# Keeping the residual of a core's own tokens token-major in an encoder block

## The chip, the cores and the metric

The kernel is one launch on the 8 cores of a Trainium2 chip. The same program runs on each core; core c is given its own 64 of the 512 tokens, and the cores exchange nothing. Each engine of a core has its own instruction stream, and the streams wait for one another by semaphores. PE is the matmul engine (TensorE; PEld is its weight load), DVE is VectorE, ACT ScalarE, POOL GpSimd, and SP the engine that issues most of the transfers. The metric is the time of the slowest core in microseconds (us), the median of several runs.

## What is computed

One encoder block over 512 tokens of width 1024, all in float32; h is the residual:

```
h = x + 0.5 * SwiGLU_1(RMSNorm(x))                  # FFN 1, inner width 2816
p = RMSNorm(h) @ w_in -> q | k | v | fourier | gate_f | gate_a
y = sigmoid(gate_f) * (Fourier(f) @ W_fb) + sigmoid(gate_a) * (Attention(q, k, v) @ W_ab)
h = h + y @ W_out
h = h + CrossAttention(RMSNorm(h, g_cross), RMSNorm(mem)) @ w_co
h = h + 0.5 * SwiGLU_2(RMSNorm(h, g_ffn2))          # FFN 2, inner width 2816
out = RMSNorm(h, g_final)

rmsnorm(x, g) = x * rsqrt(mean(x * x) + 1e-6) * g
```

## The kernel before

**Stages.** FFN 1, and the keys and values, are computed for all 512 tokens on each core, since attention needs them. For this, activations lie feature-major: tile `h` holds 128 features on the partitions and 512 tokens along the row, eight times. Each float32 weight chunk is split by ACT (`w_hi`, L491) and DVE (`w_lo`, L795) and each product is three matmuls (L355 to L357). From the query on, only the core's own 64 tokens are needed. GpSimd copies them to `h_own` (L441), also feature-major: 8 tiles of 128 features x 64 tokens.

**Units.** The products of the own tokens come in units of 512 output columns (`UNITS`; `cq` has 256). In a unit the activations are the stationary operand and the raw weights move past them (`piece`, L1293). The result is token-major: the bank `ps_b[:, u % 2]` holds 64 tokens x columns 0 to 255 on partitions 0 to 63 (`LOW`) and the same tokens x columns 256 to 511 on partitions 64 to 127 (`HIGH`). To go on, ACT or DVE copies it to `unit_sb` (`unit_out`), PE turns it feature-major with two transposes (`combine`, L1315), and DVE takes it out of `ps_d`. The units come in the order q, gf, ga, yf, ya, out, cq, co (two each but for cq), ffn2_0 to ffn2_10, down2_0, down2_1. `out`, `co` and `down2` are the three pairs that are added to the residual.

**The residual before.** For these pairs `add_own` (DVE, L1084) adds the turned bank to `h_own`, `own_gain` multiplies by the next norm's gain into `scaled`, and `own_norm` (ACT, L726) squares into `own_sq`. The sum over the features crosses partitions, so PE makes it: `own_stat` multiplies the squares with a tile of ones, four matmuls for each half (L1546 in the cross and FFN 2 norms, L1543 in the last). `own_column` turns the sum into a factor for each token on one column with 64 partitions: DVE half_mean (L825), ACT reciprocal root (L731), three DVE steps (`refine`), and a copy to the other 64 partitions (L1102). The factor is applied when the next unit leaves its bank. The last norm works on a tile of 128 features x 64 tokens, scales all of `scaled` into `final_t` (two DVE instructions), and SP and ACT each store one half.

**What sets the order.** Every engine's program is written out by hand, in the order in which it stands. SP loads the weights in 105 chunks, most of 1 MB (128 partitions x 8 KB; L403). A chunk goes into a place of a ring of 6 that grows to 21 after FFN 1, and a load waits until the place's last user is done (`chunk_used` or what `SLOT_FREE` names). Other small transfers are issued by ACT (`gain`, `rope_cos`, `rope_sin`, one half of the output).

## Time and profile before

| | us |
|---|---|
| median of 3 runs (578.82, 579.06, 600.76) | 579.06 |
| the profiled execution | 576.95 |
| its span, slowest core (core 1) | 574.9 |
| spans of the eight cores | 571.2 to 574.9 |
| PE busy | 555.8 |
| PEld busy | 434.7 |
| DVE busy | 230.3 |
| ACT busy | 173.8 |
| POOL busy | 19.5 |

The span runs from the first to the last instruction of a core; the profiled execution took 2.05 us more than the span of its slowest core. Busy times are sums over the whole span. In the windows below, each engine has its busy time with the number of its instructions in brackets; the last three columns are TensorE's granted clock as a share of full speed, the mean busy share of the core's 16 DMA engines, and what they moved in GB/s. In the chain of waits each row starts where what it needed had ended. In a timeline the bracket at the end of a row is the idle time of the engine before it and what ended it. Where one matmul of float32 operands is meant, the trace shows two records.

### The profile page before, as it was taken

To read this page: it belongs to the slowest core of one execution; us is meant where nothing else is said; L and a number is where in the kernel's file an instruction comes from. 1 tells how busy PE (TensorE), PEld (TensorE's weight loads), DVE (VectorE), ACT (ScalarE), POOL (GpSimd) and SP (SyncE) were. 2 spreads that over 40 slices of the span, in tenths; PEclk is the share of its full clock that TensorE was granted. 3 is DMA by queue.
4 is the path that set the end of the run, shared out by engine and by line. 5 is a ranking of instruction groups with operands and counts; after the bars stand their busy time and mean duration, and the time that the engine had idled before them with its cause. 6 is when DMAs were issued, how large, how long until landed. Compare 5 with 4: busy or idle time off the path is not lost.

```text
span 574.9 us, 7179 instructions; the slowest of 8 cores (571.2 to 574.9 us)
## 1 busy us (share of the span) xinstructions
PE 555.8 (97%) x3097; PEld 434.7 (76%) x3097; DVE 230.3 (40%) x279; ACT 173.8 (30%) x221; POOL 19.5 (3%) x29
## 2 busy tenths in 40 slices
PE   4999999999999999999999999999999999899995
PEld 3878888888888888888888888877875667666653
DVE  4476542642533322542541545567642232221101
ACT  4464311311322111321221333343843612310010
POOL 0000000000000000000000000010006310000000
PEclk9999999999999999999999999999999999999999
DMA  7962421311333352331211234499999999999992
GB/s 209 298 257 74 145 75 55 109 56 56 109 127 101 121 178 78 110 110 46 77 61 47 91 120 146 154 313 336 351 307 335 262 339 345 335 324 344 318 339 84
DMA packets 18031, 105.54 MB, mean 184 GB/s; under 512 B 2256, under 2 KB 2768, under 8 KB 7760
## 3 DMA queue, kind: packets, MB, share of 16 engines
q1 hardware_dynamic: 17424, 104.41, 55.5%
q10 hardware_dynamic: 576, 0.68, 0.4%
q8 instruction: 24, 0.39, 0.3%
q14 instruction: 7, 0.06, 0.1%
HBM read 104.82 MB, written 0.26 MB: 183 GB/s over the span
## 4 chain that ended last, share of the span: by engine, by line
PE 85%; DMA 9%; DVE 2%; ACT 2%; SPq 1%; issue 0%; DVEq 0%; ACTq 0%
PE ps_b L1293 13%; PE ps_a L356 6%; PE ps_a L357 6%; PE ps_a L355 6%; DMA raw<-stream 6%; PE ps_b L356 6%; PE ps_b L357 6%; PE ps_b L355 6%; PE ps_c L355 4%; PE ps_c L356 4%; PE ps_d L356 4%; PE ps_c L357 4%; PE ps_d L357 4%; PE ps_d L355 4%; DMA h<-xT 3%; PE ps_a L1404 1%
## 5 line engine op out<-in xcount | busy, mean ns | idle before, releaser
L491 ACT ACTIVATE w_hi<-raw 128x2048 fp32r<-128x2048 f32 (+3 forms) x46 | 68.5, 1498 | 67.3 <-PE ps_d L357 33.5
L795 DVE TENSOR_TENSOR w_lo<-raw,w_hi 128x2048 fp32r<-128x2048 f32 (+3 forms) x46 | 81.2, 1775 | 16.3 <-ACT w_hi L491 16.3
L355 PE MATMUL ps_a<-x_parts,w_hi 128*128 128x512 f32 x176 | 69.7, 396 | 8.1 <-DVE x_parts L812 8.1
L357 PE MATMUL ps_a<-x_parts,w_lo 128*128 128x512 f32 x176 | 69.0, 392 | 0.0
L356 PE MATMUL ps_a<-x_parts,w_hi 128*128 128x512 f32 x176 | 69.0, 392 | 0.0
L355 PE MATMUL ps_b<-x_parts,w_hi 128*128 128x512 f32 x160 | 62.7, 392 | 0.0
L357 PE MATMUL ps_b<-x_parts,w_lo 128*128 128x512 f32 x160 | 62.7, 392 | 0.0
L356 PE MATMUL ps_b<-x_parts,w_hi 128*128 128x512 f32 x160 | 62.7, 392 | 0.0
L1293 PE MATMUL ps_b<-raw,scaled 128*64 128x256 f32 (+1 forms) x448 | 50.2, 375 | 0.5 <-DVE scaled L795 0.5
L355 PEld LDWEIGHTS ps_a<-x_parts,w_hi 128*128 128x128 f32 x176 | 33.4, 190 | 15.2 <-issue 8.3
L1293 PEld LDWEIGHTS ps_b<-raw,scaled 128*64 128x64 f32 x448 | 31.9, 137 | 14.6 <-issue 2.6
L795 DVE TENSOR_TENSOR up_t<-ps_b,row_factor 128x1024 f32<-128x1024 f32 x10 | 12.2, 1224 | 68.4 <-PE ps_b L357 68.4
L491 ACT ACTIVATE ff_hi<-up_t 128x1024 fp32r<-128x1024 f32 x11 | 11.7, 1063 | 91.8 <-DVE up_t L795 91.8
L356 PEld LDWEIGHTS ps_a<-x_parts,w_hi 128*128 128x128 f32 x176 | 33.5, 190 | 7.2 <-issue 0.2
L357 PEld LDWEIGHTS ps_a<-x_parts,w_lo 128*128 128x128 f32 x176 | 33.3, 189 | 7.0
L355 PEld LDWEIGHTS ps_b<-x_parts,w_hi 128*128 128x128 f32 x160 | 30.3, 189 | 6.4
L356 PEld LDWEIGHTS ps_b<-x_parts,w_hi 128*128 128x128 f32 x160 | 30.3, 189 | 6.4
L357 PEld LDWEIGHTS ps_b<-x_parts,w_lo 128*128 128x128 f32 x160 | 30.3, 189 | 6.3
L355 PE MATMUL ps_c<-ff_hi,w_hi 128*128 128x512 f32 x88 | 34.2, 389 | 0.0
L356 PE MATMUL ps_c<-ff_lo,w_hi 128*128 128x512 f32 x88 | 34.2, 389 | 0.0
L357 PE MATMUL ps_c<-ff_hi,w_lo 128*128 128x512 f32 x88 | 34.2, 389 | 0.0
L355 PE MATMUL ps_d<-ff_hi,w_hi 128*128 128x512 f32 x88 | 34.2, 389 | 0.0
(224 smaller groups left out, 753.4 us busy)
## 6 DMA issues: line engine op xcount, KB each, us to landing
raw<-stream SPq DMA_DIRECT2D x79, 1024.0 KB, 13.6
raw<-stream SPq DMA_DIRECT2D x8, 768.0 KB, 4.8
raw<-stream SPq DMA_DIRECT2D x8, 640.0 KB, 4.3
raw<-stream SPq DMA_DIRECT2D x8, 512.0 KB, 21.4
raw<-stream SPq DMA_DIRECT2D x8, 256.0 KB, 9.8
h<-xT SPq DMA_DIRECT2D x4, 512.0 KB, 9.8
mem<-memT SPq DMA_DIRECT2D x1, 1024.0 KB, 13.7
dft<-position_dft SPq DMA_DIRECT2D x1, 256.0 KB, 15.7
```

Source lines behind the costliest of these rows:

```text
L355: nc.tensor.matmul(out, a[0], b[0], start=start, stop=False)
L356: nc.tensor.matmul(out, a[0], b[1], start=False, stop=False)
L357: return nc.tensor.matmul(out, a[1], b[0], start=False, stop=stop)
L491: return nc.scalar.activation(out, in_, ACT.Copy, scale=scale)
L795: return nc.vector.tensor_tensor(out, a, b, op)
L1293: last = nc.tensor.matmul(unit_bank(u)[rows, :], stack[:, k, :], raw[SLOT[c]][:, first:first + cols], start=k == 0, stop=k == k_tiles - 1)
L1404: last = nc.tensor.matmul(zt_bank[:, d * P:(d + 1) * P], h_turned[:, 4 * half + d, k, :], dft[:, k, :], start=k == 0, stop=k == TOKEN_TILE ...
```

## The change

**The residual.** `h_own` is turned once to `h_tokens`, in the layout of a unit's bank (partitions 0 to 63: tokens x columns 0 to 255 of each half; 64 to 127: the same tokens, columns 256 to 511). PE does this with eight matmuls against the identity (`turn_own`, placed among the turns of `h` after the values), and DVE copies the bank (128x512). From then on `add_own` adds a unit straight out of its own bank `ps_b` to `h_tokens`. ACT no longer copies `out`, `co` and `down2` to `unit_sb`; `combine` turns `h_tokens` instead of `unit_sb` for `out` and `co`, and `own_gain` multiplies by the gain while it takes the turned bank. `down2` is not turned at all.

**The norms.** ACT squares `h_tokens` and sums along the row in the same instruction (`accum_out`), into one column for each half of the columns. PE adds the two row halves with one matmul for each half against `both_halves`, a 128x128 tile that adds partition p and p + 64 and gives the sum on both; DVE makes this tile from the identity with two copies in FFN 1. The factor's steps then work on 128 partitions, and the copy to the other half goes.

**The end.** The last norm's gain is loaded as a tile of its own, `final_gain_sb` (128 x 2 KB, 256 KB), by a transfer that ACT issues after the last Silu of FFN 2. DVE multiplies each half of `h_tokens` by it into `final_t`; the factor is applied by DVE to half 0 and by ACT to half 1. Both stores wait for both. The output is token-major.

```diff
-        own_sq = at("own_sq", [P, D_TILES, OWN], X + 30)
+        h_tokens = at("h_tokens", [P, 2, COLS], X + 30)
+        squares_out = at("squares_out", [P, COLS], X + 25)
+        final_gain_sb = at("final_gain_sb", [P, 2, COLS], SM + 13)
...
-        own_stat_bank = ps_c[:, 1, 0:OWN]
+        own_turn_bank, own_stat_bank = ps_c[:, 0, :], ps_c[:, 1, 0:2]
...
-            sp.wait_ge(S["final_out"], 1)
-            sp.dma_start(outT[:, 0:4, :], final_t[:, 0:4, :]).then_inc(S["stored"], 16)
+            sp.wait_ge(S["final_out"], 2)
+            sp.dma_start(out_tokens[:, 0, :], final_t[:, 0, :]).then_inc(S["stored"], 16)
...
-                s = slice(4 * half, 4 * half + 4)
-                act.wait_ge(*taken_at(OWN_NORM_AFTER[tag] + half))
-                nc.scalar.activation(own_sq[:, s, :], h_own[:, s, :], ACT.Square).then_inc(S["own_squared"], 1)
-            def own_root(tag, cols):
+                act.wait_ge(S["unit_out"], OWN_NORM_AFTER[tag] + half + 1)
+                at_column = 2 * OWN_NORM[tag] + half
+                if at_column:
+                    act.wait_ge(S["own_squared"], at_column)
+                nc.scalar.activation(squares_out[:, :], h_tokens[:, half, :], ACT.Square,
+                                     accum_out=own_sums[:, at_column:at_column + 1]).then_inc(S["own_squared"], 1)
+            def own_root(tag):
                 n = OWN_NORM[tag]
                 act.wait_ge(S["own_neg_half"], n + 1)
-                nc.scalar.activation(cols[1], cols[0], ACT.Abs_reciprocal_sqrt, scale=-2.0)\
+                nc.scalar.activation(own_rsq[:, 0:1], own_neg_half[:, 0:1], ACT.Abs_reciprocal_sqrt, scale=-2.0)\
                     .then_inc(S["own_root"], 1)
...
-            unit_out(U["out0"])
-            unit_out(U["out1"])
             own_norm("cross", 0)
             own_norm("cross", 1)
-            own_root("cross", columns)
+            own_root("cross")
...
-            unit_out(U["down2_0"])
+            act.wait_ge(S["chunk_used"], FIRST["ga1"] + 2)
+            act.dma_start(final_gain_sb[:, :, :], final_gain).then_inc(S["final_gain_loaded"], 16)
             own_norm("final", 0)
-            unit_out(U["down2_1"])
             own_norm("final", 1)
-            own_root("final", (neg_half[:, 0:OWN], rsq[:, 0:OWN]))
+            own_root("final")
+            act.wait_ge(S["own_factor"], 3)
+            act.wait_ge(S["final_gained"], 2)
+            copy(final_t[:, 1, :], final_t[:, 1, :], own_factor[:, 3:4]).then_inc(S["final_out"], 1)
             act.wait_ge(S["final_out"], 2)
-            act.dma_start(outT[:, 4:8, :], final_t[:, 4:8, :]).then_inc(S["stored"], 16)
+            act.dma_start(out_tokens[:, 1, :], final_t[:, 1, :]).then_inc(S["stored"], 16)
...
+                        for rows in (LOW, HIGH):
+                            nc.vector.tensor_copy(both_halves[rows, :].rearrange("p (h t) -> p h t", t=OWN),
+                                                  ident[rows, rows].unsqueeze(1).to_broadcast([OWN, 2, OWN]))\
+                                .then_inc(S["both_halves"], 1)
...
+            dve.wait_ge(S["own_turned"], 1)
+            nc.vector.tensor_copy(h_tokens[:, :, :], own_turn_bank.rearrange("p (n c) -> p n c", c=COLS))\
+                .then_inc(S["h_tokens"], 1)
...
+                dve.wait_ge(S["chunk_used"], LAST_CHUNK[u] + 1)
+                nc.vector.scalar_tensor_tensor(h_tokens[:, n, :], unit_bank(u), factor, h_tokens[:, n, :],
+                                               ALU.mult, ALU.add).then_inc(S["unit_out"], 1)
+            def own_gain(gain_row, u, half):
+                s = slice(4 * half, 4 * half + 4)
                 dve.wait_ge(S["turned"], u + 1)
-                nc.vector.scalar_tensor_tensor(h_own[:, s, :], turned_bank(u).rearrange("p (m t) -> p m t", t=OWN),
-                                               factor, h_own[:, s, :], ALU.mult, ALU.add).then_inc(S["taken"], 1)
-            def own_gain(tag, gain_row, half):
-                s = slice(4 * half, 4 * half + 4)
-                dve.wait_ge(*taken_at(OWN_NORM_AFTER[tag] + half))
-                tt(scaled[:, s, :], h_own[:, s, :], gain[:, gain_row, s].unsqueeze(2).to_broadcast([P, 4, OWN]),
-                   ALU.mult).then_inc(S["own_gained"], 1)
+                tt(scaled[:, s, :], turned_bank(u).rearrange("p (m t) -> p m t", t=OWN),
+                   gain[:, gain_row, s].unsqueeze(2).to_broadcast([P, 4, OWN]), ALU.mult).then_inc(S["taken"], 1)
...
-            add_own(U["out0"], 0, 1.0)
-            own_gain("cross", G_CROSS, 0)
-            add_own(U["out1"], 1, 1.0)
-            own_gain("cross", G_CROSS, 1)
+            for half in range(2):
+                add_own(U["out0"] + half, half, 1.0)
+            for half in range(2):
+                own_gain(G_CROSS, U["out0"] + half, half)
             own_column("cross")
...
-            add_own(U["down2_0"], 0, 0.5)
-            own_gain("final", G_FINAL, 0)
-            add_own(U["down2_1"], 1, 0.5)
-            own_gain("final", G_FINAL, 1)
-            n = OWN_NORM["final"]
-            dve.wait_ge(S["own_stat"], n + 1)
-            half_mean(neg_half[:, 0:OWN], own_stat_bank, D_MODEL).then_inc(S["own_neg_half"], 1)
-            dve.wait_ge(S["own_neg_half"], n + 1)
-            refine(row_factor[:, 0:OWN], rsq[:, 0:OWN], neg_half[:, 0:OWN], newton[:, 0:OWN], S["own_root"],
-                   S["own_newton"], S["own_factor"], n)
-            dve.wait_ge(S["own_factor"], n + 1)
+            dve.wait_ge(S["own_squared"], 4)
+            dve.wait_ge(S["final_gain_loaded"], 16)
             for half in range(2):
-                s = slice(4 * half, 4 * half + 4)
-                tt(final_t[:, s, :], scaled[:, s, :], wide(row_factor[:, 0:OWN], 4), ALU.mult)\
-                    .then_inc(S["final_out"], 1)
+                add_own(U["down2_0"] + half, half, 0.5)
+                dve.wait_ge(S["unit_out"], U["down2_0"] + half + 1)
+                tt(final_t[:, half, :], h_tokens[:, half, :], final_gain_sb[:, half, :], ALU.mult)\
+                    .then_inc(S["final_gained"], 1)
+            own_column("final")
+            dve.wait_ge(S["own_factor"], 3)
+            dve.wait_ge(S["final_gained"], 2)
+            nc.vector.tensor_scalar(final_t[:, 0, :], final_t[:, 0, :], own_factor[:, 3:4], None, ALU.mult)\
+                .then_inc(S["final_out"], 1)
...
+                source = h_tokens[:, int(UNITS[u][0][-1]), :] if kind(u) in ("out", "co") else unit_sb[u % 2]
                 for i in range(n):
-                    last = nc.tensor.transpose(turned[:, :, i, :], unit_sb[u % 2][:, i * P:(i + 1) * P], ident[:, :])
+                    last = nc.tensor.transpose(turned[:, :, i, :], source[:, i * P:(i + 1) * P], ident[:, :])
...
+            def turn_own():
+                pe.wait_ge(S["h_own_kept"], 1)
+                pe.wait_ge(S["head_neg_half"], 2)
+                for i in range(4):
+                    for half, rows in enumerate((LOW, HIGH)):
+                        last = nc.tensor.matmul(own_turn_bank[rows, i * P:(i + 1) * P], h_own[:, 4 * (i // 2) + 2 * half + i % 2, :],
+                                                ident[:, :], start=True, stop=True)
+                last.then_inc(S["own_turned"], 1)
...
+            turn_own()
...
-                for d in range(4 * half, 4 * half + 4):
-                    if tag == "final":
-                        last = nc.tensor.matmul(own_stat_bank, ones[:, :], own_sq[:, d, :], start=d == 0,
-                                                stop=d == D_TILES - 1)
-                    else:
-                        last = nc.tensor.matmul(own_stat_bank[LOW, 0:2], own_sq[:, d, :], ones[:, 0:2],
-                                                start=d == 0, stop=d == D_TILES - 1)
+                if n == 0 and half == 0:
+                    pe.wait_ge(S["both_halves"], 2)
+                last = nc.tensor.matmul(own_stat_bank, both_halves[:, :],
+                                        own_sums[:, 2 * n + half:2 * n + half + 1].to_broadcast([P, 2]),
+                                        start=half == 0, stop=half == 1)
...
-            piece(U["cq"], 0, [("own_gained", 1, 0)])
+            piece(U["cq"], 0, [("taken", U["out0"] + 1, 0)])
             own_stat("cross", 1)
-            piece(U["cq"], 1, [("own_gained", 2, 4)])
+            piece(U["cq"], 1, [("taken", U["out1"] + 1, 4)])
...
-            unit(U["down2_1"], between=lambda: combine(U["down2_0"]))
+            unit(U["down2_1"])
             own_stat("final", 0)
-            combine(U["down2_1"])
             own_stat("final", 1)
...
+    shared["final_gain"] = np.ascontiguousarray(np.repeat(a["g_final"].reshape(2, 2, COLS).transpose(1, 0, 2), OWN, axis=0))
...
```

How the rows of the engines move, at the places that matter below. On VectorE, the end of the program, from the first addition of `down2` on; before:

```order
L1084 SCALAR_TENSOR_TENSOR h_own<-ps_d,h_own 128x256
L795 TENSOR_TENSOR scaled<-h_own,gain 128x256
L1084 SCALAR_TENSOR_TENSOR h_own<-ps_d,h_own 128x256
L795 TENSOR_TENSOR scaled<-h_own,gain 128x256
L825 TENSOR_SCALAR neg_half<-ps_c 128x64
L795 TENSOR_TENSOR newton<-rsq 128x64
L795 TENSOR_TENSOR newton<-newton,neg_half 128x64
L834 SCALAR_TENSOR_TENSOR row_factor<-newton,rsq 128x64
L795 TENSOR_TENSOR final_t<-scaled,row_factor 128x256 x2
```

and now:

```order
L1094 SCALAR_TENSOR_TENSOR h_tokens<-ps_b,h_tokens 128x256
L799 TENSOR_TENSOR final_t<-h_tokens,final_gain_sb 128x256
L1094 SCALAR_TENSOR_TENSOR h_tokens<-ps_b,h_tokens 128x256
L799 TENSOR_TENSOR final_t<-h_tokens,final_gain_sb 128x256
L829 TENSOR_SCALAR own_neg_half<-ps_c 128x1
L799 TENSOR_TENSOR own_newton<-own_rsq 128x1
L799 TENSOR_TENSOR own_newton<-own_newton,own_neg_half 128x1
L838 SCALAR_TENSOR_TENSOR own_factor<-own_newton,own_rsq 128x1
L1185 TENSOR_SCALAR final_t<-final_t,own_factor 128x256
```

The additions read the unit's bank `ps_b`, not the turned bank `ps_d`; the steps of the factor shrink from 64 columns to one, and one of the two last multiplications has gone to ScalarE.

On ScalarE, from the table load after the last Silu; before:

```order
L780 ACT_TABLE_LOAD
L491 ACTIVATE unit_sb_73<-ps_b 128x256
L726 ACTIVATE own_sq<-h_own 128x256
L491 ACTIVATE unit_sb_74<-ps_b 128x256
L726 ACTIVATE own_sq<-h_own 128x256
L731 ACTIVATE rsq<-neg_half 128x64
L787 DMA outT<-final_t 128x256
```

and now, from that last Silu on:

```order
L781 ACT_TABLE_LOAD
L783 DMA final_gain_sb<-final_gain 128x512
L731 ACTIVATE squares_out,own_sums<-h_tokens 128x256 x2
L737 ACTIVATE own_rsq<-own_neg_half 128x1
L494 ACTIVATE final_t<-final_t,own_factor 128x256
L791 DMA out_tokens<-final_t 128x256
```

The two copies of `down2` out of its bank are gone, a transfer has come in right behind the table load, and a multiplication ahead of the store.

On TensorE, between the values and the scores, now:

```order
L1333 MATMUL ps_d<-ident,h 128x128 x4
L1333 MATMUL ps_b<-ident,h 128x128 x4
L1357 MATMUL ps_c<-ident,h_own 64x128 x8
L1333 MATMUL ps_d<-ident,h 128x128 x4
L1333 MATMUL ps_b<-ident,h 128x128 x4
L1420 MATMUL ps_a<-dft,h_turned 128x128 x16
L1333 MATMUL ps_d<-ident,h 128x128 x4
L1333 MATMUL ps_b<-ident,h 128x128 x4
```

Before, the row with `h_own` was not there and the others stood in the same order.

## Rows read from the trace of the kernel before

**Rows 1.** Windows, core 1: us, PE PEld DVE ACT POOL busy, clock, DMA, GB/s.

```profile
384.00:555.00 171.00, 167.59 (x1354) 117.54 (x1354) 58.33 (x120) 56.22 (x110) 16.14 (x19) 1.00 1.00 327
455.00:460.00 5.00, 5.00 (x42) 3.03 (x43) 1.15 (x3) 2.39 (x6) 0.00 (x0) 1.00 1.00 206
555.00:562.00 7.00, 5.95 (x50) 3.19 (x46) 0.85 (x2) 0.80 (x2) 0.00 (x0) 1.00 0.96 365
```

**Rows 2.** The same view, core 7, the slowest but one.

```profile
555.00:562.00 7.00, 7.00 (x66) 4.43 (x64) 0.85 (x2) 0.81 (x2) 0.00 (x0) 1.00 0.55 204
```

**Rows 3.** Spans of two of the eight cores.

```profile
core 1: 574.9 us, clock 0.999
core 7: 573.7 us, clock 0.998
```

**Rows 4.** Chain of waits, core 1: start, us, what.

```profile
528.91 33.49 DMA raw<-stream
562.45 3.67 PE ps_b L1293 x32
```

**Rows 5.** Timeline of core 1, 561.5:575: start, us, engine, line, operation, [idle before].

```profile
566.13 0.63 PEld L1293 LDWEIGHTS ps_b<-raw,ff_own 128*64 128x64 f32 x8 [0.46 <-DMA raw<-stream]
567.26 0.38 ACT L491 ACTIVATE unit_sb<-ps_b 128x256 f32<-128x256 f32 x1 [9.30 <-PE ps_b L1293]
568.52 0.42 DVE L1084 SCALAR_TENSOR_TENSOR h_own<-ps_d,h_own 128x256 f32<-128x256 f32 x1 [10.54 <-PE ps_d L1315]
569.44 1.10 PE L1543 MATMUL ps_c<-own_sq,ones 128*128 128x64 f32 x8 [0.96 <-ACT own_sq L726]
570.59 0.22 DVE L825 TENSOR_SCALAR neg_half<-ps_c 128x64 f32<-128x64 f32 x1 [1.19 <-PE ps_c L1543]
572.77 0.35 ACTq L787 DMA_DIRECT2D outT<-final_t  x1
```

**Rows 6.** Timeline, 475:507: the norm column on VectorE in the cross stage.

```profile
485.17 0.15 DVE L825 TENSOR_SCALAR own_neg_half<-ps_c 64x1 f32<-64x1 f32 x1 [4.23 <-PE ps_c L1546]
486.03 0.15 DVE L834 SCALAR_TENSOR_TENSOR own_factor<-own_newton,own_rsq 64x1 f32<-64x1 f32 x1
```

**Rows 7.** Groups by shape, VectorE, ScalarE: count, busy us, mean ns, idle.

```profile
L1136 DVE TENSOR_SCALAR c_probs<-c_probs,cross_inv 128x256 f32<-128x256 f32 x2 | 0.6, 350 | 0.0
...
L491 ACT ACTIVATE unit_sb<-ps_b,own_factor 128x256 f32<-128x256 f32 x6 | 2.8, 470 | 2.7 <-PE ps_b L1293 2.7
L748 ACT ACTIVATION_READ_ACCUMULATOR c_probs<-ps_c,cross_neg_max 128x1 f32 x2 | 0.4, 196 | 0.0
```

**Rows 8.** DMA issues of the page: KB each, median us to landing.

```profile
rope_sin<-rope ACTq DMA_DIRECT2D x1, 256.0 KB, 7.5
```

**Rows 9.** Timeline 543:562 (ScalarE), then landing times of the weight stream, 380:575.

```profile
547.37 1.28 ACT L780 ACT_TABLE_LOAD   x1
...
DMA to landing us min/median/max: 7.8/21.5/35.4
```

**Rows 10.** Chain of waits: the small products that sum the squares.

```profile
483.24 0.50 PE ps_c L1546 x7
484.72 0.35 PE ps_c L1546 x7
502.55 0.82 PE ps_c L1546 x14
```

**Rows 11.** Timelines 475:507 and 543:562: two TensorE rows.

```profile
500.63 1.95 PE L1293 MATMUL ps_b<-raw,scaled 128*64 128x256 f32 x16 [0.52 <-DVE scaled L795]
...
556.61 0.44 PE L1315 MATMUL ps_d<-ident,unit_sb 128*128 128x128 f32 x2
```

**Rows 12.** Timelines 399:421 and 475:507: TensorE's turns and small products.

```profile
409.26 0.66 PE L1327 MATMUL ps_d<-ident,h 128*128 128x128 f32 x4 [0.89 <-ACT h_turned L491]
410.34 3.81 PE L1404 MATMUL ps_a<-dft,h_turned 128*128 128x128 f32 x32
...
495.36 1.15 PE L1592 MATMUL ps_d<-c_pt,memory_v 128*64 128x64 f32 x16 [0.78 <-DVE c_pt L1139]
```

More of the change, by code:

```diff
@@ L180, in encoder_block @@
         names = ["token_factor", "own_factor", "neg_max", "row_sum", "row_inv", "own_neg_half", "own_rsq",
-                 "own_newton", "cross_neg_max", "cross_sum", "cross_inv", "head_gain", "mem_column"]
+                 "own_newton", "cross_neg_max", "cross_sum", "cross_inv", "head_gain", "mem_column", "own_sums"]
         small = {n: at(n, [P, 8], SM + 2 + i / 32) for i, n in enumerate(names)}
         token_factor, own_factor, neg_max, row_sum, row_inv = (small[n] for n in names[:5])
-        own_neg_half, own_rsq, own_newton, cross_neg_max, cross_sum, cross_inv, head_gain, mem_column = \
+        own_neg_half, own_rsq, own_newton, cross_neg_max, cross_sum, cross_inv, head_gain, mem_column, own_sums = \
             (small[n] for n in names[5:])
+        both_halves = at("both_halves", [P, P], SM + 2.5)
         channel = at("channel", [P, 2 * P], SM + 3)
@@ L321, in encoder_block @@
             "c_inv", "c_scaled", "c_turned", "c_pt", "c_pv", "co_out",
-            "own_gained", "own_squared", "own_stat", "own_neg_half", "own_root", "own_newton",
-            "own_factor", "own_factor_both",
+            "both_halves", "own_turned", "h_tokens", "final_gain_loaded", "final_gained", "own_squared", "own_stat", "own_neg_half", "own_root", "own_newton",
+            "own_factor",
             "silu2", "ff2", "final_out")}
@@ L764, in _ @@
             own_norm("ffn2", 1)
-            own_root("ffn2", columns)
+            own_root("ffn2")
             act.preload_act_table(ACT.Silu)
@@ L1140, in _ @@
                 .then_inc(S["c_pt"], 1)
+            dve.wait_ge(S["own_squared"], 2)
             for half in range(2):
                 add_own(U["co0"] + half, half, 1.0)
-                own_gain("ffn2", G_FFN2, half)
+            for half in range(2):
+                own_gain(G_FFN2, U["co0"] + half, half)
             own_column("ffn2")
@@ L1440, in scores @@
                     pe.wait_ge(S["v_out"], TOKEN_TILES)
+                    pe.wait_ge(S["h_tokens"], 1)
                     pe.wait_ge(S["q_lo"], 2)
@@ L1606, in _ @@
                 if j == 0:
-                    unit(u, [("own_gained", 3, 0), ("own_gained", 4, 4)], between=ffn2_stat)
+                    unit(u, [("taken", U["co0"] + 1, 0), ("taken", U["co1"] + 1, 4)], between=ffn2_stat)
                 else:
@@ L1709 @@
     nc = _bacc.Bacc("TRN2", target_bir_lowering=False, num_devices=CORES)
-    order = ["xT", "memT", "stream", "gains", "head_gains", "rope", "channel_dft", "position_dft", "identity"]
+    order = ["xT", "memT", "stream", "gains", "head_gains", "rope", "channel_dft", "position_dft", "identity", "final_gain"]
     args = [nc.dram_tensor(name, in_maps[0][name].shape, F32, kind="ExternalInput").ap() for name in order]
-    out = nc.dram_tensor("outT", (P, D_TILES, OWN), F32, kind="ExternalOutput").ap()
+    out = nc.dram_tensor("out_tokens", (P, 2, COLS), F32, kind="ExternalOutput").ap()
     encoder_block(nc, *args, out)
     r = _run(nc, in_maps, core_ids=list(range(CORES)))
-    tokens = [r.results[core]["outT"].transpose(2, 1, 0).reshape(OWN, D_MODEL) for core in range(CORES)]
+    tokens = [r.results[core]["out_tokens"].reshape(2, OWN, 2, COLS).transpose(1, 2, 0, 3).reshape(OWN, D_MODEL) for core in range(CORES)]
     return np.concatenate(tokens).reshape(1, TOKENS, D_MODEL)
```

19 lines of the change are left out of this document (6 added, 13 removed).

## The prediction, made before the changed kernel ran

> **What bounds the kernel now.** I read three views in this order: the windows after FFN 1, the end of the chain of waits, and the timeline of the end. In the windows of the slowest core the reader should see two engines full at once: from 384 to 555 us PE is busy 167.59 of 171 us, and the 16 DMA engines are busy all the time (share 1.00) at 327 GB/s [rows 1]. The decision falls in the next 7 us. On core 1 PE is busy only 5.95 of 7 us while the DMA share is 0.96 [rows 1]; on core 7 PE is busy 7.00 of 7 and the DMA share is down to 0.55 [rows 2]. So core 1 ends by its weight stream and core 7 by its PE work, and their spans differ by only 1.2 us, 574.9 against 573.7 [rows 3]. The chain of the slowest core says the same: 33.49 us of it is a chunk of the stream, issued at 528.91 and landed at 562.40, and behind it come 3.67 us of matmuls without a gap [rows 4]. The last eight matmul records wait again for the stream, until 566.13 [rows 5].
>
> After the last weight comes a tail in which one engine works at a time. ACT takes the last unit out of its bank at 567.26, the turned unit is added on DVE at 568.52, PE sums the squares from 569.44, DVE starts on the factor at 570.59, and the second store is issued at 572.77 [rows 5]. From 567.26 to 572.77 are 5.51 us, and nothing covers any of it.
>
> **The tail.** Now the same stretch is: add out of the bank (0.42, the addition's own row [rows 5]); square with the sum along the row, 0.6 (0.38 for a copy of this shape [rows 5] up to 0.47 with a factor column, and 0.20 for reading the accumulator [rows 7]); one matmul for half 1; the factor; one multiplication. The matmul is two records. The eight records of the old sum take 1.10 [rows 5], so two take at least 0.28 and at most 1.10; I take 0.4, near the lower end, since the eight ran at an even pace of 0.14. The factor on one column stands in the cross stage: it starts at 485.17 and ends with the step at 486.03 + 0.15, 1.01 us [rows 6]; 128 partitions instead of 64 go in parallel and change nothing. The multiplication is ACT's, 0.47 by its row with a factor column [rows 7] and 0.1 for the hand-over; DVE's half (0.35 [rows 7]) is done earlier. Four hand-overs between engines at 0.05 each (569.44 + 1.10 to 570.59 [rows 5]) make 0.2. The sum is 0.42 + 0.6 + 0.4 + 1.01 + 0.57 + 0.2 = 3.2 us, against 5.51: **2.3 us less**. With the matmul at 1.10 it is 1.6 less, with 0.28 and the accumulator half hidden 2.5. DVE's product of half 1 with the gain (0.42) lies beside ACT's square. The old sum of half 0, on PE ahead of the last turn, also goes; it is inside the 5.51.
>
> **The load of the last gain.** Its 256 KB are new on engines whose share is 1.00. ACT issues it behind the table load that ends at 548.65 [rows 9], while the stream still runs. On a core that ends by its stream this moves the last chunk: 262 KB at 327 GB/s are **0.8 us more**. The bounds: nothing, where the stream is not what ends, and 1.27 us at the 206 GB/s of the worst window, which held smaller packets [rows 1]. I take 0.8, as the mean of the whole stretch. The output is as large as before.
>
> Another queue could be thought to be free, and then the tail's 2.3 us would be the whole sum. The Trainium skill speaks against that (DMA: Bandwidth & Descriptors, section "Issuing engines are not separate DMA queues"): transfers issued by different engines run on the same 16 DMA engines and interleave. By that rule the 0.8 us has to be paid. The trace agrees in that the share is 1.00 with nearly all of it in one engine's transfers.
>
> **What is on PE.** Turning `h_own` is eight matmuls, 16 records; small products ran at 1.15 / 16 = 0.07 and 3.81 / 32 = 0.12 us a record [rows 12], so 1.2 to 1.9 us. They stand where PE waits 0.89 us for ACT [rows 12], which leaves 0.3 to 1.0, say 0.65. DVE's copy (128x512) stands before its work on the keys, which waits for ACT; if that cover were gone it would cost 0.7. The sums for the cross and FFN 2 norms take 0.50 + 0.35 and 0.82 us for 28 records in the chain [rows 10]; eight records remain, some 0.5, so 1.2 less. The turn of `down2_0` goes, 0.44 [rows 11]. Ahead of FFN 2, PE waits 0.52 for `scaled` [rows 11]; a unit is now added without the ACT copy (0.38 [rows 5]), so about 0.4 of it goes. PE then has 1.2 + 0.44 + 0.4 - 0.65 = 1.4 us less to do. On core 1 this is worth nothing: the stream is late next, and a PE that is earlier only waits longer for it. The two copies for `both_halves`, in FFN 1, lie under PE's matmuls at the cost of a column operation each. In the cross stage DVE takes over two additions in place of ACT's copies of nearly the same length.
>
> **The sum.** Core 1: -2.3 + 0.8 = -1.5 us. Core 7: -2.3 - 1.4 = -3.7, that is 570.0 against 573.4 for core 1, so core 1 stays the slowest. The profiled execution goes from 576.95 to 575.45. The median of the runs shown is 2.1 us above the profiled execution; on it the forecast is 579.06 - 1.5 = **577.6 us**.
>
> **Rivals.**
>
> 1. *The end is set by PE.* Seven of eight cores are within 3.7 us of core 1, and core 7 has no wait for the stream at the end [rows 2, 3]. If in the timed runs the slowest core is of that kind, the 1.4 us on PE come on top, and the stream's 0.8 is hidden: 579.06 - 3.7 = 575.4. Against it stands that the profile's slowest core is the other kind, and the maximum of eight picks the latest stream. Chance 0.25.
>
> 2. *The gain is eaten.* The lone matmul costs 1.10 instead of 0.4, and the 256 KB pass at 206 GB/s: -1.6 + 1.27 = -0.3, 578.8. The old row cannot say how much of 1.10 is start-up. Chance 0.12.
>
> 3. *Slower: the gain tile lands late.* DVE now waits for it before its first addition of `down2_0`, and both additions and a product are queued behind that wait. If it landed 21.5 us after its issue, the median of the stream's own chunks in this stretch [rows 9], it would be there at 570.2; addition, product and addition then end at 571.6 instead of 568.5, and 3.1 us are added: 580.7, slower than before by 1.6. It decides from a landing at 568.7 on, 20 us after the issue. For it: the stream has many chunks outstanding, and the latest took 35.4 [rows 9]. Against it: a transfer of the same 256 KB from ACT's queue landed in 7.5 us in FFN 1, though beside fewer others [rows 8]. Chance 0.05.
>
> On the third, the Trainium skill (DMA: Bandwidth & Descriptors, section "Queues, rings and completion order") says that a DMA engine takes turns between the queues that have work, packet by packet; by this rule the tile does not stand behind the stream's outstanding chunks. No run here shows it yet under a full stream.
>
> **How the numbers follow.** My forecast has 0.55, the rivals 0.25, 0.12 and 0.05, and 0.03 is left for what I have not seen. The likeliest case has 577.6. The range takes in rival 1 at 575.4 and rival 2 at 578.8, each with about 1.4 us for the measurement (the profiled execution and the median differ by 2.1), and leaves out rival 3 at its full price: 574.1 to 580.3. A measurement of this kernel can tell about 2%, 11.6 us, from no change, and none of the cases comes near that: faster 0.01, within 0.97, slower 0.02.
>
> **What would show it.** In the changed kernel's profile: from DVE's last addition out of `ps_b` to the second store there should be about 2.8 us (3.2 less the addition); the load of `final_gain_sb` should land in under 12 us; on the slowest core PE should still wait for the stream near the end, with the same or a later last chunk; on the others the last weight matmul should end 1.4 us earlier. The forecast is wrong if the slowest core has no wait for the stream (rival 1), if a single row of the tail exceeds its price by half a microsecond (rival 2), or if DVE waits for a transfer before its addition of `down2_0` after 567 (rival 3). A chunk of the stream issued later than before anywhere after 384 us would mean that PE's new work has reached the ring.

## The result

The changed kernel takes **577.59 us** (median of 9 runs, lowest 575.44), the kernel before, measured beside it, 579.06 (9 runs): a ratio of 0.9975, 95% interval 0.9965 to 0.9985, that is 1.5 us less. In some executions, of either kernel, two or more cores ran at a granted clock of 0.81 to 0.98 instead of 0.99 or more and took longer; the ratios leave these executions out, and in series 1 and 3 below, where nearly every execution was so (medians of 593 to 598 us), I compare the mean span of the cores at full clock.

The profiled execution does not show this gain: its own time is 576.98 us against 576.95 before. Two of its spans, which answer to [rows 3]:

```profile
core 1: 575.2 us, clock 0.995
core 7: 573.4 us, clock 0.998
```

So in this one execution something gave back what the tail gained. The windows, core 1 (us; PE, PEld, DVE, ACT, POOL busy; clock; DMA share; GB/s), where [rows 1] stood:

```profile
384.00:555.00 171.00, 167.99 (x1347) 116.53 (x1345) 57.51 (x118) 54.30 (x109) 16.15 (x19) 1.00 1.00 320
...
555.00:562.00 7.00, 3.06 (x27) 1.57 (x24) 0.85 (x2) 0.51 (x2) 0.00 (x0) 1.00 0.98 342
```

and core 7, where [rows 2] stood:

```profile
555.00:562.00 7.00, 4.62 (x40) 2.35 (x36) 0.85 (x2) 0.51 (x2) 0.00 (x0) 1.00 1.01 344
```

PE is busy only 3.06 of the last 7 us on core 1 (5.95 before), and on core 7 only 4.62 (7.00 before), while the DMA share there went from 0.55 to 1.01. Core 7 now ends by its stream too. PE's waits for transfers, core 1 first, then core 7 (us in total, times, longest):

```profile
PE ps_b L1298 <- DMA raw<-stream: 4.8, 3, 2.1
```

```profile
PE ps_b L1298 <- DMA raw<-stream: 4.2, 5, 1.4
```

Before, core 1 lost 1.5 us in this way from 500 us on, core 6 0.6 and the other six nothing; now all eight lose 0.9 to 4.8. The end of the chain of waits, core 1, which answers to [rows 4] (start, us, what):

```profile
526.51 34.99 DMA raw<-stream
561.54 7.99 PE ps_b L1298 x56
```

The tail, in the timeline of core 1, which answers to [rows 5]:

```profile
561.54 7.96 PE L1298 MATMUL ps_b<-raw,ff_own 128*64 128x256 f32 x56 [2.07 <-DMA raw<-stream]
...
569.56 0.42 DVE L1094 SCALAR_TENSOR_TENSOR h_tokens<-ps_b,h_tokens 128x256 f32<-128x256 f32 x1 [13.38 <-PE ps_b L1298]
570.01 0.42 ACT L731 ACTIVATE squares_out<-h_tokens 128x256 f32<-128x256 f32 x1 [13.75 <-DVE h_tokens L1094]
570.01 0.42 DVE L799 TENSOR_TENSOR final_t<-h_tokens,final_gain_sb 128x256 f32<-128x256 f32 x1
570.34 0.19 ACT L731 ACTIVATION_READ_ACCUMULATOR squares_out<-h_tokens 128x1 f32 x1
...
570.58 0.38 PE L1560 MATMUL ps_c<-own_sums,both_halves 128*128 128x2 f32 x2 [0.76 <-ACT squares_out L731]
571.00 0.16 DVE L829 TENSOR_SCALAR own_neg_half<-ps_c 128x1 f32<-128x1 f32 x1 [0.56 <-PE ps_c L1560]
...
571.88 0.16 DVE L838 SCALAR_TENSOR_TENSOR own_factor<-own_newton,own_rsq 128x1 f32<-128x1 f32 x1
572.08 0.51 ACT L494 ACTIVATE final_t<-final_t,own_factor 128x256 f32<-128x256 f32 x1 [0.68 <-DVE own_factor L838]
...
572.61 0.38 ACTq L791 DMA_DIRECT2D out_tokens<-final_t  x1
```

The bank comes free for DVE at 569.56 and the second store is issued at 572.61: 3.05 us, where [rows 5] gave 5.51. The tail up to this issue is 2.46 us shorter, and every step of it is within 0.15 us of where the sum put it. Behind it stands one step that the sum left out, the landing of the stores. Before, the two were issued 0.34 us apart (572.43 and 572.77); now both wait for both halves and are issued together at 572.61, and they land later. Their time to landing on core 1, before and after:

```profile
DMA to landing us min/median/max: 1.8/1.8/1.8
```

```profile
DMA to landing us min/median/max: 1.9/2.0/2.2
```

From the end of the last weight matmul to the end of the span it is 7.73 us on core 1 before and 5.68 after, and 7.74 and 5.63 on the mean of the eight cores: of the 2.46 us, 2.1 reach the end. What moved the other way is the last weight matmul: on core 1 it ends at 569.51, 2.3 us later than before (567.22). The rest is about where those 2.3 us come from. Core 1 alone cannot say: they may be the load of 256 KB, PE's new work delaying the issues, or an execution in which the stream was late.

The second of these can be settled here. One chunk of the stream, the fourteenth from the end, on core 7, before and then after (its issue, its landing time):

```profile
L403 SPq DMA_DIRECT2D raw<-stream x1: 328/328/328, 503.6 to 503.6; - x1
...
DMA to landing us min/median/max: 26.3/26.3/26.3
```

```profile
L406 SPq DMA_DIRECT2D raw<-stream x1: 371/371/371, 500.4 to 500.4; - x1
...
DMA to landing us min/median/max: 30.7/30.7/30.7
```

It is issued 3.2 us earlier and lands 1.1 us later. On the mean of the eight cores it is issued 1.0 us earlier (501.4 against 502.4) and lands 1.8 us later. For landings from 384 to 401 us the two traces agree within 0.1 us; by 450 us the stream is 1.8 us behind, with its issues 0.2 us earlier than before. Only the last six chunks are issued later than before, by 2.0 us; in `e12` below, where the stream is not late, they are issued when they were before. So PE's new work has not held the stream back; what did in this stretch stays open.

The new load itself (its issue, who waited for its landing, its landing time; core 1):

```profile
L783 ACTq DMA_DIRECT2D final_gain_sb<-final_gain x1: 334/334/334, 544.9 to 544.9; - x1
...
  DVE h_tokens L1094: 9.8, 1
...
DMA to landing us min/median/max: 10.3/10.3/10.3
```

It is issued with the last Silu, ahead of the table load (545.21), and so 3.7 us before the 548.65 of the prediction. It lands at 555.2, DVE then adds `down2_0`, which no one needs before 569: the wait is 9.8 us long and costs nothing.

### The profile page after: what moved, and what is told of

Same layout as the page of the kernel before. It is cut to its first block, busy times and chain, and to the rows that moved or that the text cites. A ratio compares the mean times of both kernels' runs of the same rounds, so it can differ in the third digit from the quotient of the medians.

```text
span 575.2 us, 7137 instructions; the slowest of 8 cores (570.8 to 575.2 us)
## 1 busy us (share of the span) xinstructions
PE 555.3 (97%) x3073; PEld 432.8 (75%) x3073; DVE 230.1 (40%) x279; ACT 172.4 (30%) x222; POOL 19.5 (3%) x29
## 4 chain that ended last, share of the span: by engine, by line
PE 87%; DMA 9%; DVE 1%; SPq 1%; ACT 1%; issue 0%; DVEq 0%; ACTq 0%
PE ps_b L1298 13%; PE ps_a L359 7%; PE ps_a L358 7%; PE ps_a L360 7%; DMA raw<-stream 6%; PE ps_b L359 6%; PE ps_b L358 6%; PE ps_b L360 6%; PE ps_c L358 4%; PE ps_c L359 4%; PE ps_d L359 4%; PE ps_c L360 4%; PE ps_d L360 4%; PE ps_d L358 4%; DMA h<-xT 3%; PE ps_a L1420 1%
## 5 line engine op out<-in xcount | busy, mean ns | idle before, releaser
L1298 PEld LDWEIGHTS ps_b<-raw,scaled 128*64 128x64 f32 x448 | 30.6, 137 | 15.1 <-issue 2.1
L358 PE MATMUL ps_c<-ff_hi,w_hi 128*128 128x512 f32 x88 | 34.2, 389 | 0.0
L359 PE MATMUL ps_c<-ff_lo,w_hi 128*128 128x512 f32 x88 | 34.2, 389 | 0.0
L360 PE MATMUL ps_c<-ff_hi,w_lo 128*128 128x512 f32 x88 | 34.2, 389 | 0.0
L358 PE MATMUL ps_d<-ff_hi,w_hi 128*128 128x512 f32 x88 | 34.2, 389 | 0.0
```

The lines of the kernel that those rows point to most:

```text
L358: nc.tensor.matmul(out, a[0], b[0], start=start, stop=False)
L359: nc.tensor.matmul(out, a[0], b[1], start=False, stop=False)
L360: return nc.tensor.matmul(out, a[1], b[0], start=False, stop=stop)
L1298: last = nc.tensor.matmul(unit_bank(u)[rows, :], stack[:, k, :], raw[SLOT[c]][:, first:first + cols], start=k == 0, stop=k == k_tiles - 1)
```

## The experiments

Three series, each on one chip and with the kernel before beside it. **A** stands for my theory: the load displaces about its own bytes from a full stream, PE's work counts only where the stream does not end last. **B**: something else of the change slows the stream by 2 us in every execution. Beside times I use one measure of the stream: the landing of the fourteenth chunk from the end, and of the last, each as a mean over the cores at full clock. The load of the last gain is issued some 15 us after the first of these landings, so the first tells how early this execution's stream was; the time between the two tells what the end put in its way.

### Both kernels again, the gain without a load, the load alone (series 1)

`e1_after_again` and `e4_before_again` are the changed kernel and the one before, unaltered.

> The changed kernel once more, unaltered, for a second trace. In its first trace the last chunk of the weight stream landed 1.6 us later on core 1 than before the change (567.73 against 566.09) and 3.2 us later on the mean of the eight cores, where I had put 0.8 us on it; 2 us of that were there before the last gain's tile was even issued. Theory A (the added load costs 0.8 to 1.1 us and the other 2 us are how executions differ): in this trace the mean landing of the last chunk lies anywhere between 562.5 and 566, and the step in the landings between 545 and 560 us is again about 1 us. Theory B (something in the change slows the stream from 384 us on): the mean lands again at 565.5 to 566. The ratio to the kernel before: 0.997 by both.

> The kernel before once more, unaltered, for a second trace of it and as a control of the measurement. Theory A (executions differ by 2 us in when the stream ends): the mean landing of the last chunk over the eight cores lies anywhere between 562 and 566, against 562.6 in the first trace. Theory B (the change slows the stream): again within half a microsecond of 562.6. Ratio 1.000, within 0.001.

`e2_gain_by_pe` makes the gain tile on PE, in a free bank, and drops the load:

```diff
-            act.dma_start(final_gain_sb[:, :, :], final_gain).then_inc(S["final_gain_loaded"], 16)
...
-                tt(final_t[:, half, :], h_tokens[:, half, :], final_gain_sb[:, half, :], ALU.mult)\
+                tt(final_t[:, half, :], h_tokens[:, half, :], ps_a[:, 0, half * COLS:(half + 1) * COLS], ALU.mult)\
...
+                    last = nc.tensor.matmul(ps_a[rows, 0, i * P:(i + 1) * P],
+                                            gain[:, G_FINAL, d:d + 1].to_broadcast([P, OWN]),
+                                            ident[:, :], start=True, stop=True)
```

> The changed kernel without its added load: the last norm's gain is turned on the chip instead, by eight matmuls of the gain columns against the identity into a free PSUM bank, on PE between down2_0 and down2_1, and VectorE multiplies by that bank. Theory A: the load cost the stream 0.8 to 1.1 us on the cores that end by the stream, so this kernel is 0.8 to 1.1 us faster than the changed one, a ratio of 0.9955 to the kernel before; the eight matmuls (1.1 us of PE) cost nothing, since PE waits longer than that for the stream. Rival (the load was hidden, or the stream is late for another reason): ratio 0.9975 as with the changed kernel. Rival (PE ends the kernel): 1.1 us slower than the changed kernel, ratio 0.9995.

`e3_load_only` is the kernel before with the load, and DVE's wait for it, and nothing else:

```diff
+            act.dma_start(final_gain_sb[:, :, :], final_gain).then_inc(S["final_gain_loaded"], 16)
...
+            dve.wait_ge(S["final_gain_loaded"], 16)
             add_own(U["down2_0"], 0, 0.5)
```

> The kernel before with the added load alone: 256 KB issued by ScalarE behind the table load after the last Silu, waited for by VectorE ahead of down2_0; its content is not used. Theory A: on cores that end by the stream the end moves by 0.8 to 1.1 us, so the time rises by 0.5 to 1.1 us, ratio 1.001 to 1.002. Rival (hidden): 1.000. Rival (the load costs the stream the whole 3 us seen in the first trace): 1.005.

The mean span of the cores at full clock, over all runs of the series, with its standard error: before 573.42 ± 0.18, before again 573.57 ± 0.22, after again 571.16 ± 0.27, gain by PE 570.91 ± 0.22, load only 574.69 ± 0.31. The whole change gains 2.3 us here; the load alone costs 1.1 to 1.3; to take the load out of the changed kernel gives 0.25 ± 0.35, not told apart from nothing, where 0.8 to 1.1 had been expected. In the second traces the last chunk lands at 565.2 us in `e1` and at 562.8 in `e4`, on the mean: theory A allowed both, and the second cannot tell A from B.

The expectation for `e2` also said that its eight matmuls cost nothing. Their row on core 3:

```profile
554.18 1.04 PE L1627 MATMUL ps_a<-ident,gain 128*64 128x128 f32 x16
```

Four of the six full-clock cores of this trace, and two of the four of its repeat `e9`, have no wait for the stream after 500 us; on these PE carries the 1.04 us. `e2` and `e9` thus trade the load against work on PE, and their time says nothing of the load alone.

### The load doubled and doubled again (series 2)

`e5_four_small` is the kernel without the load, with four dead loads of 256 KB (rows of 2 KB) at its place; `e6_one_large` has one dead load of 1 MB (rows of 8 KB).

```diff
+            for tile in dead:
+                act.dma_start(tile[:, :, :], small_rows).then_inc(S["dead_loaded"], 16)
```

> The kernel with the gain turned by PE and no added load (e2), plus four dead loads of 256 KB each in rows of 2 KB, issued by ScalarE behind the last Silu; their content is used nowhere. In the first looks the changed kernel's stream ended about 1.5 us later than that of e2 on undisturbed cores, twice what 256 KB cost at the stream's own rate. Theory A (bytes count): 1 MB costs 1.05 MB / 327 GB/s = 3.2 us, so the last chunk lands 3.2 us later than in e2 (563.7 on the mean), at 566.9, as in e6. Theory B (rows of 2 KB cost more than their bytes): four times 1.5, 6 us, so it lands at 569.7, 2.8 us later than in e6.

```diff
+            act.dma_start(dead[:, :], stream[0, :, :]).then_inc(S["dead_loaded"], 16)
```

> The same as e5 with one dead load of 1 MB in rows of 8 KB, as the stream's own chunks have, in place of the four. Both theories: 3.2 us later than e2, last landing at 566.9 on the mean of undisturbed cores. If it lands 6 us later, ScalarE's queue, not the size of its rows, is what costs.

Measured: 580.49 us, ratio to before 1.0029 (1.0007 to 1.0052), and 580.14 us, 1.0031 (1.0012 to 1.0049); the kernel before has 578.76 in this series. PE waits for the stream in `e6_one_large`, slowest core:

```profile
PE ps_b L1299 <- DMA raw<-stream: 5.5, 4, 3.3
```

A megabyte in this place turns the gain into a loss, and it makes no difference whether its rows are 2 or 8 KB: bytes are what counts. In the traces of all series but `e3`, which has no core at full clock, from the fourteenth chunk before the end to the last one:

| load at the end | kernels | cores | us between |
|---|---|---|---|
| none | before, `e4`, `e2`, `e9` | 24 | 34.0, 34.1, 34.2, 33.8 |
| 256 KB | after, `e1`, `e12` | 22 | 35.4, 35.2, 35.1 |
| 4 x 256 KB | `e5` | 8 | 37.4 |
| 1 MB | `e6` | 8 | 37.4 |

Single cores spread by 1 us (standard deviation 0.5 to 1.5). 256 KB cost 35.23 - 34.05 = 1.2 us, 1 MB costs 3.4. On all these cores the last chunk was issued before the load at the end was, so the longer stretch does not come from later issues. Against `e2` (34.2) both loads of 1 MB cost the expected 3.2; the last landings, 568.2 and 569.1, are later than the expected 566.9, as the fourteenth chunk was itself 1.4 and 2.2 us later than in `e2`.

### The same two kernels with a light stream (series 2)

30 of the 35 chunks of FFN 2 are loaded by half (14.7 MB less); the products use what stands in the other half, so the output is not the reference's. `e7_before_light` is before with this edit, `e8_after_light` after.

```diff
+                if c in LIGHT:
+                    cols = cols // 2
                 sp.dma_start(raw[b][:, 0:cols], stream[c, :, 0:cols]).then_inc(raw_loaded[b], 16)
```

> The kernel before with 30 of the 35 weight chunks of FFN 2 loaded by half only, so 14.7 MB or some 45 us less of the stream; the products use what lay in the other half. Takes the stream off the end of every core. Theory A: PE sets the end on all cores, none waits for the stream after 500 us, and the time is that of the cores that PE ended in the first trace: spans of 571 to 573.7, ratio to the kernel before 0.998 to 1.000.

> The changed kernel with the same light stream. Theory A: with the stream off the end, the changed kernel shows its whole saving: 2.3 to 2.5 us in the tail and about 1.4 us on PE, so it is 3.7 to 4 us faster than e7, ratio to the kernel before 0.992 to 0.994. Rival (PE's saving is not there, turn_own and the new waits eat it): 2.3 to 2.5 us faster than e7 only. In the unchanged stream this 1.4 us went into longer waits for weights.

Measured: 576.22 and 571.97 us, ratios 0.9967 (0.9956 to 0.9977) and 0.9902 (0.9884 to 0.9919). Of `e8_after_light`, slowest core, these are the longest waits of PE from 380 us on, and none for a transfer; then the window:

```profile
PE ps_d L1611 <- DVE c_pt L1149: 0.8, 1, 0.8
PE ps_c L1564 <- ACT squares_out L735: 0.8, 1, 0.8
```

```profile
555.00:562.00 7.00, 7.00 (x68) 4.69 (x66) 0.85 (x2) 0.51 (x2) 0.00 (x0) 1.00 0.00 0
```

and of `e7_before_light` two waits that the change takes away:

```profile
PE ps_d L1331 <- ACT h_turned L495: 0.9, 1, 0.9
...
PE ps_b L1297 <- DVE scaled L799: 0.5, 1, 0.5
```

With the stream out of the way the change gains 4.2 us by the median time instead of 1.5, a little more than the 3.7 to 4 expected; the mean span of the cores falls by 3.7 (572.64 to 568.93). The mean end of the last weight matmul goes from 564.80 to 563.23, 1.6 us earlier; from there to the end it takes 5.64 us instead of 7.74, which is the other 2.1. That is about the first rival's sum (2.3 + 1.4) in a kernel where its condition holds, and it shows that PE's saving is real, and that the full stream takes most of it back. `e7` itself came out faster than its expectation (0.998 to 1.000): the stream costs the kernel before 2.5 us (578.76 - 576.22), so its slowest core does mostly end by the stream, as the forecast had it against the first rival.

### Timed again, a finer end, the tile behind the stream (series 3)

`e12_after_timed` is the changed kernel again and `e9_gain_by_pe_timed` is `e2_gain_by_pe` again.

> The changed kernel once more, unaltered, as the reference of this call: ratio 0.9975 to the kernel before, last landing 565 to 566 on the mean, the gain's tile landing 9 to 10 us after its issue. Against theory B of the first call: if its stream is again 1 to 2 us behind that of the kernel before at the 49th of the last 62 chunks, four looks in a row say so.

> The kernel of e2 (gain turned by PE, no added load), beside the changed kernel on the same chip. In the traces the stretch from the 49th of the last 62 chunks to the last one took 34.0, 34.1 and 34.2 us without the load and 35.4 and 35.2 with it. Theory A: the load costs 1.2 us of stream; this kernel is 0.9 to 1.2 us faster than e12, ratio to the kernel before 0.9955. Rival: no difference, 0.9975.

`e10_finer_end` is `e9` with smaller last chunks, `e11_gain_behind_stream` the changed kernel whose tile SP loads behind the last chunk of weights:

```diff
-DOWN2_SPLIT = [[4, 4, 4, 4, 4, 2], [4, 4, 4, 4, 2, 2, 2]]
+DOWN2_SPLIT = [[4, 4, 4, 4, 4, 2], [4, 4, 4, 4, 2, 2, 1, 1]]
```

> The same, and the stream's last chunk of 512 KB cut into two of 256 KB. If the end of the stream sets the end of the kernel, PE has four matmul records after the last landing instead of eight: 0.5 us less than e9 if the small chunks land no later, ratio 0.9945 to 0.995. Rival (smaller rows cost the stream what PE gains, or PE ends most cores): as e9.

```diff
+            sp.dma_start(final_gain_sb[:, :, :], final_gain).then_inc(S["final_gain_loaded"], 16)
             sp.wait_ge(S["final_out"], 2)
...
-            act.dma_start(final_gain_sb[:, :, :], final_gain).then_inc(S["final_gain_loaded"], 16)
```

> The changed kernel with the gain's tile issued by SP behind the last weight chunk, so that it stands in the stream's own queue: the late landing that I had priced as the slower rival. Theory A (a queue is served in order; two queues share): issued at about 537 it lands right behind the last chunk, near 566 on the mean, some 29 us after its issue, while from ScalarE's queue it took 9 to 10. The last chunk is then 1.2 us earlier than in e12 (564.5), VectorE waits for the tile and then does addition, product, addition in a row: 0.9 us later than the stream alone would allow, so about the time of e12, ratio 0.997 to 0.999. Rival (the tile lands well before the last chunk): ratio as e12 or better, and no wait.

Mean spans of the cores at full clock: before 573.15 ± 0.13, `e12` 570.08 ± 0.26, `e9` 570.67 ± 0.25, `e10` 570.14 ± 0.29, `e11` 570.04 ± 0.26. The change gains 3.1 us here. The kernel without the load is 0.6 ± 0.4 us longer than the one with it, against 0.25 shorter in series 1: by time, to replace the load by work on PE gains nothing, where 0.9 to 1.2 had been expected. The finer end gives 0.5 ± 0.4, the size that I expected and too small to be shown.

The profiled execution of `e12_after_timed` took 573.15 us. Its slowest core, and PE's wait for the stream on it:

```profile
core 3: 571.4 us, clock 0.999
```

```profile
PE ps_b L1298 <- DMA raw<-stream: 2.0, 2, 1.4
```

Here the fourteenth chunk from the end lands at 528.48 on the mean core; in the changed kernel's first trace it was 530.39, in the two of before 528.56 and 528.75. The same program was 1.9 us later in one execution than in another, before the new load was issued. Theory B, 2 us in every execution, falls with this; that the change makes the stream late by less, or only in some executions, is not excluded by three traces (530.39, 529.92, 528.48) against two. The last chunk lands at 563.6 here, earlier than the 565 to 566 expected, and the tile 9.1 us after its issue, as expected. On the mean core the last weight matmul ends at 565.20 before, at 566.95 in the first trace of after, at 564.79 in `e12`.

In `e11_gain_behind_stream` the tile's landing time, and what DVE and PE do (core 0):

```profile
DMA to landing us min/median/max: 25.6/25.6/25.6
```

```profile
559.78 3.62 PE L1297 MATMUL ps_b<-raw,ff_own 128*64 128x256 f32 x32
...
561.35 0.42 DVE L1093 SCALAR_TENSOR_TENSOR h_tokens<-ps_b,h_tokens 128x256 f32<-128x256 f32 x1 [14.72 <-DMA final_gain_sb<-final_gain]
...
563.45 0.42 DVE L1093 SCALAR_TENSOR_TENSOR h_tokens<-ps_b,h_tokens 128x256 f32<-128x256 f32 x1 [1.22 <-PE ps_b L1297]
```

The same 256 KB that landed 8.6 to 10.6 us after issue from ACT's queue (10.3 on core 1 above) take 25.4 to 26.9 from SP's on the cores at full clock, behind the chunks that are outstanding there; 29 had been expected. On core 0 the tile lands at 561.3, DVE waits 14.72 us, and there are still 2.1 us until the last unit can be added, so nothing is paid. On core 1 it is paid:

```profile
561.58 0.42 DVE L1093 SCALAR_TENSOR_TENSOR h_tokens<-ps_b,h_tokens 128x256 f32<-128x256 f32 x1 [16.39 <-DMA final_gain_sb<-final_gain]
562.03 0.42 DVE L798 TENSOR_TENSOR final_t<-h_tokens,final_gain_sb 128x256 f32<-128x256 f32 x1
562.38 0.42 DVE L1093 SCALAR_TENSOR_TENSOR h_tokens<-ps_b,h_tokens 128x256 f32<-128x256 f32 x1
```

Addition, product and addition run without a gap, and the tail behind the last weight matmul takes 6.0 us on cores 1 and 7, where it takes 5.6 to 5.7 on the others: the third rival's mechanism, at 0.35 us. `e11` and `e12` do not differ in time.

## Why the prediction came out as it did

The forecast of 577.6 us met the median of 577.59. That it met it so closely is luck: the measured gain is 1.5 us with an interval of 0.9 to 2.0, and several terms of the sum were off. With the tail at its measured 2.1 us and the load at 1.2, the sum for a core that ends by its stream would be -0.9, not -1.5.

- **The tail** (-2.3): right up to the issue of the second store, -2.46. The store is issued 572.61 - 569.98 = 2.6 us after the addition's end, where 2.8 was named. The lone matmul, whose price I had to choose between 0.28 and 1.10, takes from 570.58 to DVE's start at 571.00, 0.42; square and accumulator take 0.52 where I had 0.6. The second rival, that the gain is eaten by these, had its test here and failed it. The landing of the stores, which the sum left as it was, takes 0.35 us more, so the whole tail gives 2.1.
- **The load** (+0.8): that it displaces bytes of the stream was right, the size too small. The traces give 1.2 us for 256 KB and 3.4 for 1 MB; at the stream's mean rate, as I worked it out, they would be 0.8 and 3.2. The 1.2 lies within the bounds given, near the upper, and its uncertainty of some 0.3 from the spread of single cores does not exclude 0.8. `e3_load_only` says 1.1 to 1.3 by time, with an error of 0.4.
- **PE** (-1.4, worth nothing on core 1): the sum was right, two of its terms were not, and they cancel. The row of the turn of `h_own` and the one behind it, then the squares' sums of the FFN 2 norm and the row behind:

```profile
407.12 1.09 PE L1357 MATMUL ps_c<-ident,h_own 128*64 128x128 f32 x16
...
408.15 0.66 PE L1333 MATMUL ps_d<-ident,h 128*128 128x128 f32 x4
```

```profile
500.57 0.61 PE L1560 MATMUL ps_c<-own_sums,both_halves 128*128 128x2 f32 x4
501.11 1.08 PE L1298 MATMUL ps_b<-raw,scaled 128*64 128x256 f32 x8
```

  The turn lasts 1.09 us, less than my 1.2 to 1.9, and stands where PE waited 0.89 [rows 12]. How far each trace is at six places, as means over the eight cores of a trace (us):

| | before | after | `e7` | `e8` |
|---|---|---|---|---|
| `h_own` copied, ahead of all changes but `both_halves` | 374.03 | 373.74 | 374.07 | 373.92 |
| first product behind the turns | 410.13 | 409.92 | 410.16 | 410.08 |
| `co_own`, behind the cross norm | 496.32 | 495.82 | 496.37 | 495.98 |
| first Silu of FFN 2 | 507.12 | 505.94 | 507.17 | 506.11 |
| last Silu of FFN 2 | 546.85 | 545.68 | 546.90 | 545.85 |
| last weight matmul ends | 565.20 | 566.95 | 564.80 | 563.23 |

  In the light pair the turn of `h_own` costs 0.07 us, not 0.65; the cross norm gives 0.3 and the FFN 2 norm with its wait 0.7, together 1.0 instead of 1.6; the turn of `down2_0` gives 0.5. The four records above hold PE for 0.54 us, where I had some 0.5 for all eight. From `h_own` on that makes 1.4. Under the full stream the first five rows move in the same way, and what PE has gained by 546 us, 1.2 (0.3 of it there at the first row), it loses behind 553 us in waits for the stream: the last weight matmul ends later in two traces (566.95 and 566.29 against 565.20) and 0.4 us earlier in the third.
- **Who ends last**: the step that failed is that core 7 would gain 3.7 us (2.3 + 1.4) and the cores without a wait for the stream would finish their last weight matmul 1.4 us earlier. In the changed kernel's trace core 7 waits 4.2 us for the stream, its last weight matmul ends at 567.78 instead of 565.95, and its span is 0.3 us shorter, not 3.7. I had read a DMA share of 0.55 on core 7 [rows 2] as slack in the stream. Its last chunk landed at 563.11, and the matmuls behind a last chunk take 1.13 us where PE waits for it, so the slack was 1.7 us: less than a PE that is 1.4 us earlier and a load of 1.2 us take together, and this stream was late besides. Nor is core 1 the slowest as such: in the timed runs of the changed kernel that enter the ratio the slowest core is 0, 1, 3, 5, 6 or 7. The maximum hid this miss, since core 1 was the bound in either reading.
- **The profiled execution** (576.95 to 575.45): missed, it took 576.98. Its stream was some 2 us late before the load began; in `e12` the same program took 573.15. The comparison of two single traces would have said that the change does nothing; nine runs of each say 1.5 us.
- **The third rival**: the tile landed after 10.3 us, under the 12 named, and its issue 3.7 us earlier than I had put it widened the margin. The Trainium skill (DMA: Bandwidth & Descriptors, section "Queues, rings and completion order") says that a DMA engine takes turns between the queues that have work. The traces agree: 10.3 us from a queue of its own, 25.6 from the stream's queue.

What stays open: why the mean spans fall by 2.3 and 3.1 us in series 1 and 3 where the medians of the result fall by 1.5. They are not the same measure. The time is that of the slowest of eight cores, and in both series the spans spread more in the changed kernel (standard deviation 1.7 and 1.4 us against 1.2 and 1.0), which for eight like cores would take an estimated 0.7 and 0.5 us off the gain of the slowest; in series 3 that leaves most of the difference. Nor is it known what sets how early a stream is in one execution. Of the variants none was shown to beat the changed kernel.

## What to carry to other kernels

A serial tail behind the last transfer can be priced step by step from rows of the same shapes elsewhere in the trace, but it has to be followed to the landing of the last store, not to its issue. Where PE and the stream are both nearly full, work saved on PE is worth only what slack the stream has on the slowest core, and bytes added at the end come back at about the stream's rate or somewhat above it: so keep late loads small, and give them a queue of their own. Whether a load ahead of the full stretch would be free was not tried. When a sum of small terms comes out right, look at the terms one by one: here two misses of 0.6 us cancelled. And before a difference of 1 or 2 us between two traces is explained, look at whether a point ahead of the changed place has moved too.

## What I had not expected of the hardware

- The stream of one and the same program is not equally early in each execution: the fourteenth chunk from the end landed at 530.39, 529.92 and 528.48 us on the mean core in three traces of the changed kernel, with its issue at 501.4 to 501.9 in all three.
- 2 KB and 8 KB rows cost the same here: 37.4 us between the two landings, and 1.0029 and 1.0031 of the time before, for the same megabyte.
- Two stores of the same bytes land 1.8 us after issue when issued 0.34 us apart, and 1.9 and 2.2 us when issued at once (core 1, before and after); no run isolates this.
- The read of ScalarE's accumulator is an instruction of its own, 0.19 us, and starts before the end of the operation that fills it (570.34 against 570.01 + 0.42).
